# Gated delta rule on one core: DVE's 32x32 transposes and corner merges in the inverse, projections summed in 256 columns, DVE's order rewritten

### Which function is being tuned?

```python
CHUNK, SEQ, D_MODEL, GDN_K_HEADS, GDN_V_HEADS = 64, 256, 2048, 16, 32

def gated_delta_rule_chunked(q, k, v, g, beta):
...
    gc = jnp.cumsum(g, axis=-1)
    idx = jnp.arange(CHUNK)
    causal = idx[:, None] >= idx[None, :]
    strict = idx[:, None] > idx[None, :]
    decay = jnp.where(causal, jnp.exp(jnp.minimum(gc[..., :, None] - gc[..., None, :], 0.0)), 0.0)
    kb = k * beta[..., None]
    m = jnp.where(strict, jnp.einsum('bhnid,bhnjd->bhnij', kb, k) * decay, 0.0)
    eye = jnp.eye(CHUNK, dtype=m.dtype)
    t_inv = lax.linalg.triangular_solve(eye + m, jnp.broadcast_to(eye, m.shape),
                                        left_side=True, lower=True, unit_diagonal=True)
    u = jnp.einsum('bhnij,bhnjd->bhnid', t_inv, v * beta[..., None])
    w = jnp.einsum('bhnij,bhnjd->bhnid', t_inv, kb * jnp.exp(gc)[..., None])
    qk = jnp.where(causal, jnp.einsum('bhnid,bhnjd->bhnij', q, k) * decay, 0.0)
    g_last = gc[..., -1]
    qg = q * jnp.exp(gc)[..., None]
    kd = k * jnp.exp(g_last[..., None] - gc)[..., None]

    def step(state, xs):
        qg_n, kd_n, w_n, u_n, qk_n, gl_n = xs
        v_new = u_n - jnp.einsum('bhck,bhkv->bhcv', w_n, state)
        o_n = (jnp.einsum('bhck,bhkv->bhcv', qg_n, state)
               + jnp.einsum('bhij,bhjv->bhiv', qk_n, v_new))
        state = state * jnp.exp(gl_n)[..., None, None] + jnp.einsum('bhck,bhcv->bhkv', kd_n, v_new)
        return state, o_n

...
def gdn_mixer(hn, w_in, conv_w, a_log, dt_bias, o_norm, w_out):
    bsz, seq, _ = hn.shape
    proj = hn @ w_in
    qkv = proj[..., :GDN_CONV_DIM]
    z = proj[..., GDN_CONV_DIM:GDN_CONV_DIM + GDN_VAL_DIM]
    b = proj[..., GDN_CONV_DIM + GDN_VAL_DIM:GDN_CONV_DIM + GDN_VAL_DIM + GDN_V_HEADS]
    a = proj[..., GDN_CONV_DIM + GDN_VAL_DIM + GDN_V_HEADS:]
    qkv = jax.nn.silu(causal_depthwise_conv(qkv, conv_w))
    q = qkv[..., :GDN_KEY_DIM].reshape(bsz, seq, GDN_K_HEADS, GDN_HEAD_K)
    k = qkv[..., GDN_KEY_DIM:2 * GDN_KEY_DIM].reshape(bsz, seq, GDN_K_HEADS, GDN_HEAD_K)
    v = qkv[..., 2 * GDN_KEY_DIM:].reshape(bsz, seq, GDN_V_HEADS, GDN_HEAD_V).astype(jnp.float32)
    rep = GDN_V_HEADS // GDN_K_HEADS
    q = jnp.repeat(l2_normalize(q), rep, axis=2) * (GDN_HEAD_K ** -0.5)
    k = jnp.repeat(l2_normalize(k), rep, axis=2)
    beta = jax.nn.sigmoid(b.astype(jnp.float32))
    g = -jnp.exp(a_log.astype(jnp.float32)) * jax.nn.softplus(a.astype(jnp.float32) + dt_bias.astype(jnp.float32))
    o = gated_delta_rule_chunked(q, k, v, g, beta)
    o = rms_norm(o, o_norm) * jax.nn.silu(z.reshape(bsz, seq, GDN_V_HEADS, GDN_HEAD_V).astype(jnp.float32))
    return o.reshape(bsz, seq, GDN_VAL_DIM).astype(hn.dtype) @ w_out

...
def reference(x, p, norm_mix, ...):
    h = x
    for i in range(DEPTH):
        j = i // N_MIXERS
        hn = rms_norm(h, norm_mix[i])
        if i % N_MIXERS == 0:
            mix = gdn_mixer(hn, gdn_w_in[j], gdn_conv_w[j], gdn_a_log[j], gdn_dt_bias[j],
                            gdn_o_norm[j], gdn_w_out[j])
        else:
            mix = s5_mixer(hn, s5_w_in[j], s5_lam_re[j], s5_lam_im[j], s5_log_step[j],
                           s5_b_re[j], s5_b_im[j], s5_c_re[j], s5_c_im[j], s5_d[j], s5_w_out[j])
        h = h + mix.astype(h.dtype)
        h = h + squared_relu_mlp(rms_norm(h, norm_mlp[i]), mlp_w_up[i], mlp_w_down[i]).astype(h.dtype)
        gate = jax.nn.sigmoid((rms_norm(h, norm_ple[i]) @ ple_w_gate[i]).astype(jnp.float32))
        h = h + (gate * (p[i] @ ple_w_proj[i]).astype(jnp.float32)).astype(h.dtype)
    return rms_norm(h, norm_final)
```

### Which lines change?

In 93 of the 96 projection chunks of the delta rule (`together`) the product of `w_hi` with 512 columns becomes two products of 256 columns that accumulate into the same columns as the product with `w_lo`; an ACT copy (`whole_copy`) then takes the sum out, and the DVE addition goes. In the core, PE's transposes for PT and D and its products for P2 and P4 transposed become DVE transposes of 32 x 32 blocks. The merges compute 64 columns for each matrix where they did 128, use `Mp` unmasked in place of `L1` and `L2`, and ACT writes only the corner blocks into `RT` where DVE subtracted the whole matrix. The second block's correction by the state is a product of the keys with the state, added on DVE (`Vb_less`), in place of `Kbe` and `nW`. DVE's sequence over a head is written out in one new order, and ACT's order within the steps is moved in places.

```diff
+        second_16 = lambda t_, m: t_[:, m, :].rearrange("p (i h q) -> p i h q", i=4, h=2)[:, :, 1, :]
+        second_half = lambda t_, m: t_[:, m, :].rearrange("p (i h q) -> p i h q", i=2, h=2)[:, :, 1, :]
+        packed = lambda t_, m: t_[:, :, :].rearrange("p m q -> p (m q)")[:, 64 * m:64 * m + 64]
...
-                eng.matmul(a[:, :], w_hi[par][:, w], rhs[:, k0 + kt, :], start=(k0 + kt == 0), stop=False)
+                if together:
+                    eng.matmul(a[:, 0:NT], w_hi[par][:, w], rhs[:, k0 + kt, 0:NT], start=(k0 + kt == 0), stop=False)
+                    eng.matmul(a[:, 0:NT], w_hi[par][:, w], rhs[:, k0 + kt, NT:2 * NT], start=False, stop=False)
+                else:
+                    eng.matmul(a[:, :], w_hi[par][:, w], rhs[:, k0 + kt, :], start=(k0 + kt == 0), stop=False)
                 mm = eng.matmul(a[:, 0:NT], w_lo[par][:, w], rhs[:, k0 + kt, 0:NT], start=False,
                                 stop=(k0 + kt == kend - 1))
             mm.then_inc(S("weights_used"), 1)
+        def whole_copy(eng, n_end, par, dst):
+
+            eng.wait_ge(S("weights_used"), 4 * n_end)
+            eng.activation(dst, acc[par][:, 0:NT], ACT.Copy).then_inc(S("acc_freed"), 1)
...
@@ -637,26 +652,20 @@
                         mm = pe.matmul(bk[:, m * P:(m + 1) * P], lhs[:, m, :], rhs[:, m, :], start=True, stop=True)
                 mm.then_inc(S(name), 1)
 
-            corner = lambda t_, m, cols: t_[:, :, :].rearrange("p m q -> p (m q)")[0:64, 64 * m:64 * m + cols]
-
             def core(r, s):
                 w = lambda name, k=1, o=1: pe.wait_ge(S(name), k * r + o)
                 if s == 0:
                     w("P_ready")
-                    four(A, Pm, None, "PT_turned", True)
+                    w("PT_ready")
+                    four(C, PT, Pm, "power_done")
                 elif s == 1:
-                    w("power_out", 4, 1)
-                    four(C, PT, Pm, "power_done")
-                    four(F, Pm, PT, "power_done")
-                elif s == 2:
-                    w("power_out", 4, 2)
+                    w("power_out", 3, 1)
                     w("RT_ready", 7, 1)
                     four(A, P2, RT, "R_done")
                     w("transposed_out", 2, 1)
                     four(C, P2T, P2, "power_done")
-                    four(F, P2, P2T, "power_done")
-                elif s == 3:
-                    w("power_out", 4, 3)
+                elif s == 2:
+                    w("power_out", 3, 2)
                     w("RT_ready", 7, 2)
                     four(A, P4, RT, "R_done")
                     w("transposed_out", 2, 2)
@@ -665,38 +674,38 @@
                     for b in range(2):
                         mm = pe.matmul(B[:, b * P:(b + 1) * P], kq[:, 1, b, :], kq[:, 0, b, :], start=True, stop=True)
                     mm.then_inc(S("qk_done"), 1)
-                elif s == 4:
-                    w("power_out", 4, 4)
+                elif s == 3:
+                    w("power_out", 3, 3)
                     w("RT_ready", 7, 3)
                     four(A, P8, RT, "R_done")
                     w("o_log")
-                    for b in range(2):
-                        mm = pe.transpose(E[:, b * P:(b + 1) * P], kq[:, 1, b, :], ident)
-                    mm.then_inc(S("kv_turned"), 1)
+                    pe.transpose(E[:, 0:P], kq[:, 1, 0, :], ident).then_inc(S("kv_turned"), 1)
+                elif s == 4:
+                    w("RT_ready", 7, 4)
+                    for m in range(4):
+                        mm = pe.matmul(A[0:112, 64 * m:64 * m + 64], Mp[:, m, 0:112], second_16(RT, m), start=True, stop=True)
+                    mm.then_inc(S("X_done"), 1)
                 elif s == 5:
-                    w("RT_ready", 7, 4)
-                    four(C, RT, None, "D_turned", True)
-                    w("L_ready", 2, 1)
-                    four(A, L1, RT, "X_done")
-                elif s == 6:
                     w("Dm_ready", 3, 1)
                     w("WT_ready", 3, 1)
-                    four(C, Dm, WT, "R_done")
+                    for m in range(4):
+                        mm = pe.matmul(C[0:112, 64 * m:64 * m + 64], Dm[:, m, 0:112], packed(WT, m), start=True, stop=True)
+                    mm.then_inc(S("R_done"), 1)
+                elif s == 6:
+                    w("RT_ready", 7, 5)
+                    for m in range(4):
+                        mm = pe.matmul(A[0:96, 64 * m:64 * m + 64], Mp[:, m, 0:96], second_half(RT, m), start=True, stop=True)
+                    mm.then_inc(S("X_done"), 1)
                 elif s == 7:
-                    w("RT_ready", 7, 5)
-                    four(A, RT, None, "D_turned", True)
-                    w("L_ready", 2, 2)
-                    four(F, L2, RT, "X_done")
-                elif s == 8:
                     w("Dm_ready", 3, 2)
                     w("WT_ready", 3, 2)
-                    four(C, Dm, WT, "R_done")
-                elif s == 9:
+                    for m in range(4):
+                        mm = pe.matmul(C[0:96, 64 * m:64 * m + 64], Dm[:, m, 0:96], packed(WT, m), start=True, stop=True)
+                    mm.then_inc(S("R_done"), 1)
+                elif s == 8:
                     w("RT_ready", 7, 6)
-                    four(A, RT, None, "D_turned", True)
                     for m in range(4):
-                        mm = pe.matmul(F[:, 64 * m:64 * m + 64], Mp[64:128, m, :], RT[64:128, m, 64:128],
-                                       start=True, stop=True)
+                        mm = pe.matmul(A[0:64, 64 * m:64 * m + 64], Mp[:, m, 0:64], RT[:, m, 64:128], start=True, stop=True)
                     mm.then_inc(S("X_done"), 1)
                     pe.wait_ge(S("gated"), 6 * r + 4)
                     w("lengths_read")
@@ -704,38 +713,34 @@
                         for hd in range(2):
                             mm = pe.transpose(Dk[:, (2 * b + hd) * P:(2 * b + hd + 1) * P], y[:, 2 + hd, b * P:(b + 1) * P], ident)
                     mm.then_inc(S("kv_turned"), 1)
-                elif s == 10:
+                elif s == 9:
                     w("Dm_ready", 3, 3)
                     w("WT_ready", 3, 3)
                     for m in range(4):
-                        mm = pe.matmul(C[:, 64 * m:64 * m + 64], corner(Dm, m, P), corner(WT, m, 64), start=True, stop=True)
+                        mm = pe.matmul(C[0:64, 64 * m:64 * m + 64], Dm[:, m, 0:64], packed(WT, m), start=True, stop=True)
                     mm.then_inc(S("R_done"), 1)
-                elif s == 11:
+                elif s == 10:
                     w("RT_ready", 7, 7)
-                    w("sides_ready", 5, 3)
+                    w("sides_ready", 3, 2)
                     for hd in range(2):
                         mm = pe.matmul(A[:, hd * P:(hd + 1) * P], RT[:, hd, :], Vb[:, hd, :], start=True, stop=True)
                     mm.then_inc(S("chunk_done"), 1)
-                    w("sides_ready", 5, 1)
-                    for hd in range(2):
-                        mm = pe.matmul(F[:, hd * P:(hd + 1) * P], Kbe[:, hd, :], RT[:, 2 + hd, :], start=True, stop=True)
-                    mm.then_inc(S("chunk_done"), 1)
-                elif s == 12:
+                elif s == 11:
                     w("VN_ready", 2, 1)
-                    w("sides_ready", 5, 2)
                     for hd in range(2):
                         mm = pe.matmul(C[:, hd * P:(hd + 1) * P], kd[:, hd, :], VN[:, hd, :], start=True, stop=True)
                     mm.then_inc(S("chunk_done"), 1)
                     w("qkT_ready")
                     for hd in range(2):
                         mm = pe.matmul(B[:, hd * NT:hd * NT + P], VN[:, hd, :], qkT[:, hd, :], start=True, stop=True)
+                elif s == 12:
+                    w("sides_ready", 3, 3)
+                    pe.matmul(F[:, 0:NT], kq[:, 1, 1, :], state[:, :, :].rearrange("p h v -> p (h v)"), start=True,
+                              stop=True).then_inc(S("chunk_done"), 1)
                 elif s == 13:
-                    w("sides_ready", 5, 5)
-                    w("sides_ready", 5, 4)
+                    w("Vb_less")
                     for hd in range(2):
-                        dst = A[:, (2 + hd) * P:(3 + hd) * P]
-                        pe.matmul(dst, RT[:, 2 + hd, :], Vb[:, 2 + hd, :], start=True, stop=False)
-                        mm = pe.matmul(dst, nW[:, hd, :], state[:, hd, :], start=False, stop=True)
+                        mm = pe.matmul(A[:, (2 + hd) * P:(3 + hd) * P], RT[:, 2 + hd, :], Vb[:, 2 + hd, :], start=True, stop=True)
                     mm.then_inc(S("chunk_done"), 1)
                 elif s == 14:
                     w("qeT_ready")
                     if s == 16 and not last:
                         squared_lengths(r + 1)
                     core(r, s)
...
+                elif s == 4:
+                    w("X_done", 3, 1)
```

(191 more changed lines are left out.)

119 lines of the change are left out of this document (28 added, 91 removed).

### What does the profiler show before the change?

The page is one execution under the profiler, slowest core; times in us unless marked ns, Lnnn a source line. Parts: engine busy times, 40 slices in busy tenths (PEclk is TensorE's granted clock), DMA queues, the critical chain, the costliest instruction groups (busy, mean ns, idle before and its releaser), DMA issues.

```text
span 3243.9 us, 62859 instructions
## 1 busy us (share of the span) xinstructions
PE 3146.5 (97%) x19574; PEld 2764.1 (85%) x19574; DVE 2270.8 (70%) x4218; ACT 1688.4 (52%) x3583; POOL 820.1 (25%) x1372
## 2 busy tenths in 40 slices
PE   5999999999989999999999998998999999999998
PEld 4889898898978888888888887887888888888887
DVE  5677777777755588767887766885667755676566
ACT  5565656666554455544555555333555544455444
POOL 1000000000010089888888840662000000000000
PEclk8999999999999999999999999999999999999999
DMA  6444444444447877877777877786766777667755
GB/s 163 112 128 113 117 126 107 132 111 123 116 121 183 206 194 203 220 215 196 203 208 202 215 196 192 223 240 175 188 180 188 193 194 184 187 188 192 186 153 141
DMA packets 1047697, 560.62 MB, mean 173 GB/s; under 512 B 47664, under 2 KB 1035472, under 8 KB 1047104
## 3 DMA queue, kind: packets, MB, share of 16 engines
q1 hardware_dynamic: 980608, 495.38, 57.5%
q10 hardware_dynamic: 58160, 37.63, 4.0%
q0 software_dynamic: 8848, 26.59, 2.7%
HBM read 530.40 MB, written 29.13 MB: 172 GB/s over the span
## 4 chain that ended last, share of the span: by engine, by line
PE 84%; DVE 6%; DMA 4%; issue 3%; ACT 2%; SPq 1%; ACTq 0%; DVEq 0%
PE bank L293 46%; PE bank L294 24%; PE bank L637 5%; DVE w_lo L281 3%; DMA u_scratch<-u 2%; PE bank L635 1%; DMA uf<-u_scratch 1%; ACT w_hi L275 1%; DVE tiles L1929 1%; DVE tiles L308 1%; DVE normed L1941 1%; PE bank L698 1%; SPq L477 1%; PE bank L711 0%; PE bank L600 0%
## 5 line engine op out<-in xcount | busy, mean ns | idle before, releaser
L293 PE MATMUL bank<-act,w_hi 128*128 128x512 f32 x4352 | 1583.1, 405 | 20.1 <-DVE act L330 7.4
L281 DVE TENSOR_TENSOR w_lo<-raw,w_hi 128x512 fp32r<-128x512 f32 x1856 | 1308.4, 754 | 175.7 <-ACT w_hi L275 163.3
L294 PE MATMUL bank<-act,w_lo 128*128 128x256 f32 x4352 | 1218.2, 280 | 0.0
L293 PE MATMUL bank<-mid,w_hi 128*128 128x512 f32 x3072 | 1080.5, 396 | 10.2 <-DVE w_lo L281 9.2
L275 ACT ACTIVATE w_hi<-raw 128x512 fp32r<-128x512 f32 x1856 | 1037.0, 619 | 65.8 <-PE bank L294 43.0
L293 PEld LDWEIGHTS bank<-act,w_hi 128*128 128x128 f32 x4352 | 820.1, 188 | 208.5 <-DVE w_lo L281 14.3
L294 PE MATMUL bank<-mid,w_lo 128*128 128x256 f32 x3072 | 860.7, 280 | 0.0
L294 PEld LDWEIGHTS bank<-act,w_lo 128*128 128x128 f32 x4352 | 824.4, 189 | 5.0 <-issue 4.1
L293 PEld LDWEIGHTS bank<-mid,w_hi 128*128 128x128 f32 x3072 | 577.6, 188 | 145.5 <-issue 12.9
L294 PEld LDWEIGHTS bank<-mid,w_lo 128*128 128x128 f32 x3072 | 581.7, 189 | 0.2 <-issue 0.2
L303 ACT ACTIVATE tiles<-bank 128x256 f32<-128x256 f32 x384 | 146.2, 381 | 588.5 <-PE bank L294 584.5
(11 more groups left out here) (325 smaller groups left out, 2945.3 us busy)
## 6 DMA issues: line engine op xcount, KB each, us to landing
raw<-in_mlp_w_up_dram SPq DMA_DIRECT2D x128, 1024.0 KB, 6.6
raw<-in_mlp_w_down_dram SPq DMA_DIRECT2D x128, 1024.0 KB, 6.2
raw<-in_gdn_w_in_dram SPq DMA_DIRECT2D x96, 1024.0 KB, 6.0
raw<-in_gdn_w_out_dram SPq DMA_DIRECT2D x32, 1024.0 KB, 6.5
raw<-in_ple_w_gate_dram SPq DMA_DIRECT2D x32, 1024.0 KB, 6.3
raw<-in_s_w_out_dram SPq DMA_DIRECT2D x28, 1024.0 KB, 6.9
raw<-in_s_w_in_dram ACTq DMA_DIRECT2D x10, 1024.0 KB, 12.3
c_scratch<-c_pow ACTq DMA_DIRECT2D x32, 256.0 KB, 4.5
```

The lines of the kernel that those rows point to most:

```text
L281: eng.tensor_tensor(w_lo[par][:, c], raw[slot][:, c], w_hi[par][:, c].bitcast(F32), ALU.subtract).then_inc(S("lo_ready"), 1)
L293: eng.matmul(a[:, :], w_hi[par][:, w], rhs[:, k0 + kt, :], start=(k0 + kt == 0), stop=False)
L294: mm = eng.matmul(a[:, 0:NT], w_lo[par][:, w], rhs[:, k0 + kt, 0:NT], start=False, stop=(k0 + kt == kend - 1))
```

### How long did it take before?

| what | value |
| --- | --- |
| time, median of 3 | 3257.27 us (3251.82 to 3262.97) |
| the profiled execution: its own time, its span | 3245.55 us, 3243.9 us |
| PE, busy share of the span | 97% |
| PE, weight loads | 85% |
| DVE | 70% |
| ACT | 52% |
| POOL | 25% |
| chain that ended last, by engine | PE 84%, DVE 6%, DMA 4%, issue 3%, ACT 2% |

### What did the forecast say?

PE was taken to bound the delta rule stage. Core records -66 us, projections +10 and waits +6 sum to -50 us, giving 3207 us, range 3178 to 3250 (faster 0.78, the same 0.07, slower 0.15).

### Did it help?

New time over old: 0.9833, so faster.

The changed kernel takes 3200.31 us (median of 4, 3196.5 to 3208.2) where the kernel before took 3260.12 us on the same chip: a ratio of 0.9833, 95% interval 0.9807 to 0.9858, or about 54 us less by the ratio (the two medians lie 59.8 us apart). The page of the changed kernel has a span of 3206.5 us, PE busy 97%, weight loads 86%, DVE 70%, ACT 52%; its profiled execution took 3208.2 us.

A forecast was written before the change was run, and what follows sets the result against it.

The forecast's parts named there:

- Records that leave the core: In each head's core, 37 matmul records of 0.111 us leave: 4.1 us a head, 66 us over 16 heads.
- Merges: In the core's merges, halving the columns brings nothing more: eight records of 64 columns take 1.03 us with their wait.
- Third product in the projections: In 1488 projection row blocks, a third matmul and weight load adds 0.00 to 0.015 us each, about 10 us.
- three loads at 0.129 us: Slower case, projections: three loads in a row add 0.04 us a block, 60 us; with longer waits 3275 us; slower 0.15.
- Waits: PE's waits for DVE's transposes and ACT's corners: covered by a quarter projection, 1.4 us; allowed 0.4 us a head, 6 us.
- ACT's 57% as slack: In the delta rule stage ACT is busy 57.42 of 100 us; its savings matter only as slack.

### Why the prediction came out right, and where its steps missed

**The main cause.** The change makes the kernel about 54 us faster (ratio 0.9833) because PE, which was busy 100.00 of 100 us in the stage of the delta rule, has less to do in the core of each head: 20.01 us before, 14.39 after, 5.62 us less, over 16 heads 90 us. About 2.5 us a head, 40 us over 16 heads, go back in the projections. A head fell from 55.15 to 51.99 us, which with an earlier first head is 52.5 us in the traces. With eight of the removed PE products done again (16 records, results unread) a head took 1.79 us more, the time of the products, and the kernel 3235.01 us. So PE's work sets the time of this stage. A lighter DVE or ACT could have gained by itself only where PE waits for them, and in the kernel before no wait of PE's repeats from head to head.

**Sum and direction: right, in part by luck.** 3207 us was forecast, 3200.31 measured, with 50 us of gain forecast and about 54 measured. Two terms of the sum were off in opposite directions: the core gained about 1.5 us a head more than forecast, and waits cost about 1 us a head more.

**Records that leave the core: right.** The forecast was 37 records a head of 0.111 us, 4.1 us, with the one wide product with the state counted as four records. In the traces 39 leave (178 to 139), as that product is two records, 0.24 us together. Without the merges the core lost 4.2 us.

**Merges: the step that failed.** The prediction said that halving the merges' columns brings nothing more, since records of 64 columns take no less, 1.03 us for eight. The merges have 48 records a head before and after, and they went from 5.31 to 3.89 us. The sentence holds for the columns that stream through: with all 128 columns of weights loaded, eight records take 0.81 us with 128 streamed columns and with 64. But the change narrows the weights as well, to 112, 96 and 64 columns, and the sentence left that out. With all weight columns loaded again, the merges took 4.87 us, so the narrow weights are worth 0.98 us. The other 0.44 come from the last merge's two products, which already streamed 64 columns before but used 64 of the 128 rows: 1.03 us each, against 0.81 with all rows and all columns of weights. That 1.03 was not the price of a record of 64 columns: between the records inside the group lie 0.111 to 0.112 us, as with all rows, and what makes it long is its edges, 0.160 us for the first record and 0.202 for the last.

Inside a group in the changed kernel one record follows the other by 0.098 us with 112 columns of weights, 0.085 with 96 and 0.058 with 64. The Trainium skill, page "TensorE: Matmul & The Clock Gate", section "LDWEIGHTS (loading the stationary operand)", says that a weight load's time goes with the columns of the weights, P / 1.2 ns, and not with the rows: as an estimate by that page 107 ns for 128 columns, 93 for 112, 80 for 96 and 53 for 64. By that rule, the trace agrees at all four widths, each record about 5 ns above the estimate. That fewer rows don't help agrees as well (0.111 to 0.112 us inside a group with 64 rows).

**Third product in the projections: right.** Forecast 0.00 to 0.015 us a block. With the split alone put into the kernel before, 0.0096 us a block and about 11 us of the kernel's time (ratio 1.0035). The feared three loads at 0.129 us did not come: three narrow products take 0.35 to 0.36 us.

**Waits: allowance too small, and put in the wrong place.** 0.4 us a head was allowed for DVE's transposes and ACT's corners. These cost nothing that can be seen: in the changed kernel PE has no wait for a transpose or for a corner that repeats from head to head, and ahead of the last merge the corners are there 0.83 us before PE needs them. But the projections grew by 2.49 us a head, and the third product explains only 0.9 of it. The largest part of the rest is the wait for the next head's squares, which ACT makes late: the record ahead of the product that sums them takes 1.13 us in place of 0.12, and the product itself 0.11 longer, 1.12 us in all (0.85 of it shows as idle time of PE). Next comes 0.25 us ahead of the second block's last product with the inverse, which starts 0.055 us after DVE has added the correction by the state. 0.09 is the longer step ahead of the last merge's first product, and about 0.2 stays unexplained. The decays stand behind the squared outputs, where the kernel before had them ahead, and lengthen an unbroken run of ACT to the inverse lengths of the keys, on which DVE's key matrix and the next head depend. With decays and squares merely exchanged the wait reappeared at the start of the next head (51.89 us a head); with the decays ahead of the squared outputs, in time in which ACT was idle, a head took 50.88 us and the kernel 3191.93 (ratio 0.9802, an interval that overlaps the changed kernel's). The forecast had read ACT's 57% as slack and not looked at where in the head ACT works without a gap.

**Left open.** What DVE's lighter work and its new order are worth by themselves was not tried, and of the records that left the core only the 16 of the products for P2 and P4 transposed were put back. Why groups with 64 rows or 64 columns of weights have longer edges was not looked into.

### What carries over to other kernels?

Where PE is busy without a gap, count its records before and after, but price each by a record of the same form, with the same columns of weights, and by its starts inside a group, as the mean of a short group mixes in its edges. Here the narrow weights took a record inside a group from 0.111 us (128 columns) to 0.058 (64), and halving the streamed columns under full weights brought nothing (0.81 us for eight both ways). A wide product split in two for the sake of a simpler sum cost only 0.0096 us a block, since three narrow products of 0.12 us take about what the wide one of 0.23 and the narrow one of 0.12 took. And once PE is relieved, look at the longest unbroken run of the next engine between two heads: an engine that is busy 64% of the time can hold the loop, and an exchange within that run only moves the wait, while work moved out of it into an idle stretch gave 1.1 us a head.

### What was not expected of the hardware?

- Records of f32 products with 64 streamed columns followed each other inside a group by 0.111, 0.098, 0.085 and 0.058 us with 128, 112, 96 and 64 columns of weights: the weights' width sets it, and with 128 columns of weights 128 streamed columns took no longer (0.111).
- Using 64 rows in place of 128 changed nothing inside a group (0.111 to 0.112 us), but the group's edges grew: the first and last of eight records took 0.160 and 0.202 us, and eight together 1.03 against 0.81. Groups with 64 columns of weights also had longer edges: 0.209 us for the record ahead in place of 0.120, and 0.107 for the first in place of 0.055.
- DVE's transpose in blocks of 32 x 32 of a 128 x 512 f32 matrix took 0.71 us, about what its copy of the same size took (0.69 us).
